# Modulation products from strips of 128 weight rows, four column blocks in the four column quarters of the TensorE array

## The edit

`mod_w` comes in strips: 128 rows by 2048 columns, 1 MB, 8 KB in a row. Each strip is one of the eight steps of four column blocks: four matmuls with 32 stationary columns (2 conditioning vectors, 30 columns of zeros) write to partitions 0, 32, 64 and 96 onwards of one PSUM bank, and eight strips complete it. VectorE adds the bias (and, where a scale is in it, one and the gain) on 128 partitions, straight from PSUM into `mod`, now 128 x 3 x 512. ScalarE's copies, the small transfers into `mod` and the memset of the gain are gone; bias and gain are loaded with more, smaller broadcasts. Buffers hold 8, 4, 6 and 6 strips of 1 MB where 3, 2, 3 and 3 blocks of 2 MB were held. `broadcast_row` reads 2 partitions instead of 4 or 8. The first norm's `h` lies in the tile `S` instead of a tile of its own.

```diff
@@ -99,8 +99,8 @@
     q, k = np.arange(SEQ).reshape(2, P), np.arange(SEQ)
     band = np.where(np.abs(q[:, :, None] - k[None, None, :]) <= 128, 0.0, -BIG).transpose(1, 0, 2)
     band = np.concatenate([np.zeros_like(band), band], axis=2)
-    one = np.zeros((40, 2), f)
-    one[2:4, 0], one[36:38, 1] = 1.0, 1.0
+    one = np.zeros((P, 2), f)
+    one[64:, 0], one[:64, 1] = 1.0, 1.0
     iota16 = np.tile(np.arange(16, dtype=f), (P, 1))
     out = dict(k_emb=emb, k_window=two_sided.reshape(2, P, 2 * HY_CH).transpose(1, 0, 2), k_dft=dft, k_masks=masks,
                k_pair=head_pair, k_rope=rope, k_rot=rot, k_swap=swap, k_band=band, k_iota=iota16, k_one=one,
@@ -296,27 +296,25 @@
         for dst, src in self.cond_rows:
             sp.dma_start(dst, src).then_inc(self.cond_in, 16)
         mod.first_loads(sp)
-        sp.wait_ge(self.zeroed, 1)
+        sp.wait_ge(self.zeroed, 2)
         for dst, src in self.wide:
             sp.dma_start(dst, src).then_inc(self.rows_in, 16)
-        mod.later_traffic(sp)
 
     def scalar(self, ac):
-        g, mod = self.g, self.mod
+        g = self.g
         ac.wait_ge(self.tp_done, 1)
-        ac.activation(g.cond[:], self.ps[:, DEPTH, 0:2 * KD].rearrange("p (w k) -> p k w", w=2), ACT.Sigmoid).then_inc(self.silu_done, 1)
+        ac.wait_ge(self.zeroed, 1)
+        ac.activation(g.cond[:, :, 0:2], self.ps[:, DEPTH, 0:2 * KD].rearrange("p (w k) -> p k w", w=2), ACT.Sigmoid).then_inc(self.silu_done, 1)
         ac.dma_start(g.X[:, 0:2, :], g.dram["ctx"][0].rearrange("(i p) d -> p i d", p=P)).then_inc(self.loaded, 16)
         ac.dma_start(g.X[:, 2:4, :], g.dram["x"][0].rearrange("(i p) d -> p i d", p=P)).then_inc(self.loaded, 16)
         for dst, name in self.consts:
             ac.dma_start(dst[:], g.dram[name]).then_inc(self.loaded, 16)
         for l in range(DEPTH):
             ac.dma_start(g.sink[:, l, :], g.dram["attn_sink"][l:l + 1, :].to_broadcast([P, AT_HQ])).then_inc(self.loaded, 16)
-        for n in range(mod.count):
-            mod.take(ac, n)
         yield
 
     def gpsimd(self, po):
-        self.mod.gain_ones(po)
+        po.memset(self.g.cond[:], 0.0).then_inc(self.zeroed, 1)
         po.memset(self.rows[:], 0.0).then_inc(self.zeroed, 1)
         po.memset(self.g.ones[:], 1.0)
 
@@ -336,7 +334,7 @@
         g, mod = self.g, self.mod
         step = chained(ve, self.v_done)
         ve.wait_ge(self.silu_done, 1)
-        (ve.tensor_tensor(g.cond[:], g.cond[:], self.ps[:, DEPTH, 0:2 * KD].rearrange("p (w k) -> p k w", w=2), ALU.mult)).then_inc(self.cond_done, 1)
+        (ve.tensor_tensor(g.cond[:, :, 0:2], g.cond[:, :, 0:2], self.ps[:, DEPTH, 0:2 * KD].rearrange("p (w k) -> p k w", w=2), ALU.mult)).then_inc(self.cond_done, 1)
         for l in range(DEPTH):
             ve.wait_ge(self.tp_done, 2 + l)
             step(ve.tensor_copy(g.par[:, l, :], self.ps[:, l, 0:P]))
@@ -345,95 +343,75 @@
             step(ve.tensor_scalar(g.omka[:, l, :], g.par[:, l, a:a + 2], -1.0, 1.0, ALU.mult, ALU.add))
         ve.wait_ge(self.loaded, 16 * (2 + len(self.consts) + DEPTH))
         step(ve.tensor_scalar(g.sink8[:], g.sink[:], float(AT_HD) ** 0.5, None, ALU.mult))
-        mod.finish(ve)
+        mod.finish(ve, 0)
         yield
 
 
 class Modulation(Stage):
 
 
-    def __init__(self, ph, l, which, buffers, bank=None):
+
+
+    COLS = 4 * BANK
+
+    def __init__(self, ph, l, which, buffers, banks=None):
         g = ph.g
         self.g, self.l, self.which, self.WB = g, l, which, buffers
-        self.ps, self.w = (bank if bank is not None else ph.psum("mod_ps", [P, BANK]))[0:2, :], ph.sb("mod_w", [P, buffers, KD, BANK])
-        self.first = (0, 2 * D // BANK)[which]
-        self.count = (2 * D // BANK, 4 * D // BANK)[which]
+        self.first, self.groups = ((0, 1), (1, 2))[which]
+        self.count = self.groups * KD
         self.steps = self.count + 1
-        self.rows = K = (4, 8)[which]
-        self.at = (0, 32)[which]
-        self.bias, self.gain = (ph.sb(n, [self.at + K, D])[self.at:self.at + K, :] for n in ("mod_bias", "mod_gain"))
-        self.pair = ph.sb("mod_pair", [2, 2, BANK])
-        self.out = g.mod[which]
+        self.ps = banks if banks is not None else ph.psum("mod_ps", [P, self.groups, BANK])
+        self.w, self.bias, self.gain = ph.sb("mod_w", [P, buffers, self.COLS]), ph.sb("mod_bias", [P, self.groups, BANK]), ph.sb("mod_gain", [P, BANK])
+        self.out = g.mod[:, self.first:self.first + self.groups, :]
+        self.scale = (slice(64, P), slice(0, 64))[which]
         self.landed = [ph.sem(f"mod_w_landed{b}") for b in range(self.WB)]
-        self.moved = [ph.sem(f"mod_moved{b}") for b in range(2)]
-        self.ones_set, self.rows_in, self.product_done, self.taken, self.finished = ph.sems(
-            "mod_ones_set", "mod_rows_in", "mod_product_done", "mod_taken", "mod_finished")
-
-    def gain_ones(self, eng):
-        eng.memset(self.gain, 1.0).then_inc(self.ones_set, 1)
+        self.rows_in, self.product_done, self.summed, self.finished = ph.sems("mod_rows_in", "mod_product_done", "mod_summed", "mod_finished")
 
     def load_rows(self, dma):
-        part = 0 if self.which == 0 else 2
-        for q in range(self.rows // 2):
-            src = self.g.dram["mod_b"][self.l:self.l + 1, (part + q) * D:(part + q + 1) * D]
-            dma.dma_start(self.bias[2 * q:2 * q + 2, :], src.to_broadcast([2, D])).then_inc(self.rows_in, 16)
-        r = (2, 4)[self.which]
-        dma.wait_ge(self.ones_set, 1)
-        dma.dma_start(self.gain[r:r + 2, :], self.g.dram[f"norm{self.which + 1}_g"][self.l:self.l + 1, :].to_broadcast([2, D])).then_inc(self.rows_in, 16)
+        for n in range(self.groups):
+            for q in range(4):
+                c = (self.first + n) * self.COLS + q * BANK
+                dma.dma_start(self.bias[32 * q:32 * q + 32, n, :], self.g.dram["mod_b"][self.l:self.l + 1, c:c + BANK].to_broadcast([32, BANK])).then_inc(self.rows_in, 16)
+        for half in range(2):
+            at = self.scale.start + 32 * half
+            src = self.g.dram[f"norm{self.which + 1}_g"][self.l:self.l + 1, half * BANK:(half + 1) * BANK]
+            dma.dma_start(self.gain[at:at + 32, :], src.to_broadcast([32, BANK])).then_inc(self.rows_in, 16)
 
     def load(self, dma, n):
         if n >= self.WB:
             dma.wait_ge(self.product_done, n - self.WB + 1)
-        wv = self.g.dram["mod_w"][self.l].rearrange("(k p) n -> p k n", p=P)
-        c = (self.first + n) * BANK
-        dma.dma_start(self.w[:, n % self.WB, :, :], wv[:, :, c:c + BANK]).then_inc(self.landed[n % self.WB], 16)
+        k, c = n % KD, (self.first + n // KD) * self.COLS
+        dma.dma_start(self.w[:, n % self.WB, :], self.g.dram["mod_w"][self.l][k * P:(k + 1) * P, c:c + self.COLS]).then_inc(self.landed[n % self.WB], 16)
 
     def product(self, pe, n):
         pe.wait_ge(self.landed[n % self.WB], 16 * (n // self.WB + 1))
-        if n:
-            pe.wait_ge(self.taken, n)
-        for k in range(KD):
-            mm = pe.matmul(self.ps, self.g.cond[:, k, :], self.w[:, n % self.WB, k, :], start=k == 0, stop=k == KD - 1)
+        k = n % KD
+        for q in range(4):
+            mm = pe.matmul(self.ps[32 * q:32 * q + 32, n // KD, :], self.g.cond[:, k, :], self.w[:, n % self.WB, q * BANK:(q + 1) * BANK],
+                           start=k == 0, stop=k == KD - 1)
         mm.then_inc(self.product_done, 1)
 
-    def take(self, ac, n):
-        ac.wait_ge(self.product_done, n + 1)
-        if n >= 2:
-            ac.wait_ge(self.moved[n % 2], 16 * (n // 2))
-        ac.activation(self.pair[:, n % 2, :], self.ps, ACT.Copy).then_inc(self.taken, 1)
-
-    def move(self, dma, n):
-        dma.wait_ge(self.taken, n + 1)
-        q, half = n // 2, n % 2
-        dma.dma_start(self.out[2 * q:2 * q + 2, half * BANK:(half + 1) * BANK], self.pair[:, n % 2, :]).then_inc(self.moved[n % 2], 16)
+    def finish(self, ve, n):
+        if n == 0:
+            ve.wait_ge(self.rows_in, 16 * (4 * self.groups + 2))
+        ve.wait_ge(self.product_done, KD * (n + 1))
+        if n == self.groups - 1:
+            ve.scalar_tensor_tensor(out=self.out[:, n, :], in0=self.ps[:, n, :], scalar=self.g.one[:, self.which:self.which + 1], in1=self.bias[:, n, :],
+                                    op0=ALU.add, op1=ALU.add).then_inc(self.summed, 1)
+            ve.wait_ge(self.summed, 1)
+            ve.tensor_tensor(self.out[self.scale, n, :], self.out[self.scale, n, :], self.gain[self.scale, :], ALU.mult).then_inc(self.finished, 1)
+        else:
+            ve.tensor_tensor(self.out[:, n, :], self.ps[:, n, :], self.bias[:, n, :], ALU.add).then_inc(self.finished, 1)
 
     def first_loads(self, dma):
         for n in range(min(self.WB, self.count)):
             self.load(dma, n)
         self.load_rows(dma)
 
-    def later_traffic(self, dma):
-        for n in range(self.count):
-            self.move(dma, n)
-            if n + self.WB < self.count:
```

(49 more changed lines are left out.)

## The computation

```python
for i in range(DEPTH):                      # DEPTH = 2, D = 1024, mod_w (DEPTH, D, 6*D), float32
    sh1, sc1, g1, sh2, sc2, g2 = jnp.split((c_s @ mod_w[i] + mod_b[i])[:, None, :], 6, axis=-1)
    csh1, csc1, cg1, csh2, csc2, cg2 = jnp.split(cc_s @ mod_w[i] + mod_b[i], 6, axis=-1)
    hl = rmsnorm(xl, norm1_g[i]) * (1.0 + sc1) + sh1
    hc = rmsnorm(xc, norm1_g[i]) * (1.0 + csc1) + csh1
...
    # x += g1 * token_mixer(h); then h = rmsnorm(x, norm2_g) * (1 + sc2) + sh2; x += g2 * peer_ffn(h)
    # peer_ffn: every token sums 128 experts, rows of two tables gathered by index
```

## Baseline

| | before |
|---|---|
| time, median of 3 | 3452.35 us (3449.9 to 3464.69) |
| the profiled execution's own time | 3437.16 us |
| its span, granted TensorE clock | 3435.3 us, 0.864 |
| PE (TensorE) busy | 2573.9 us, 75% |
| DVE (VectorE) busy | 2078.1 us, 60% |
| POOL (GpSimd) busy | 1744.6 us, 51% |
| ACT (ScalarE) busy | 623.4 us, 18% |
| transfers | 951.85 MB, mean 277 GB/s |
| modulation products (L396) in the `mod_ps` bank | 256 passes, 116.6 us; 128 more inside attention, in the `expert_sum` bank |
| modulation weight transfers | 24 of 2048 KB, median 19.4 us from issue to landing |

### Its profile

One profiled execution on the slowest core, in us unless ns is written; L12 is line 12 of the kernel. 1 busy time (PEld: TensorE's weight loads), 2 busy tenths in 40 slices (PEclk: granted clock), 3 DMA queues, 4 the chain that ended last, 5 costly groups with the idle time before them and its releaser, 6 DMA issues. The chain is left out here.

```text
span 3435.3 us, 36246 instructions
## 1 busy us (share of the span) xinstructions
PE 2573.9 (75%) x12687; PEld 1393.5 (41%) x12687; DVE 2078.1 (60%) x4613; ACT 623.4 (18%) x1477; POOL 1744.6 (51%) x1562
## 2 busy tenths in 40 slices
PE   6976886669776987967777697787867766666676
PEld 3723663226443644522234353155554622222222
DVE  1224449876687874898566776322353698656564
ACT  1123211112123211121011221021331111100011
POOL 0000016776665764688777677500000367777775
PEclk8987987989887998998889898988578889889888
DMA  5340148999977988899999899932002689999998
GB/s 186 106 165 32 51 135 299 351 354 395 368 263 255 329 330 302 326 337 347 386 399 397 334 353 374 401 127 72 1 2 87 240 302 352 372 409 392 409 409 335
DMA packets 313482, 951.85 MB, mean 277 GB/s; under 512 B 27710, under 2 KB 86341, under 8 KB 312920
## 3 DMA queue, kind: packets, MB, share of 16 engines
q0 software_dynamic: 221184, 805.40, 62.3%
q1 hardware_dynamic: 90518, 141.47, 11.8%
q10 hardware_dynamic: 1602, 2.67, 0.2%
HBM read 948.30 MB, written 1.05 MB: 276 GB/s over the span
## 5 line engine op out<-in xcount | busy, mean ns | idle before, releaser
L1778 PE MATMUL expert_sum<-expert_rows,diag 128*128 128x512 f32 x2204 | 1226.4, 698 | 508.2 <-DMA expert_rows<-in_peer_v,experts 440.0
L1752 POOL DMA_INDIRECT expert_rows<-in_peer_u,experts x768 | 873.0, 1137 | 781.1 <-DVE experts L1634 410.7
L1752 POOL DMA_INDIRECT expert_rows<-in_peer_v,experts x768 | 861.9, 1122 | 313.6 <-issue 205.3
L1778 PEld LDWEIGHTS expert_sum<-expert_rows,diag 128*128 128x128 f32 x2204 | 443.7, 217 | 1174.8 <-DMA expert_rows<-in_peer_v,experts 710.2
L1823 DVE CUSTOM_DVE_ANT_0 expert_rows<-expert_rows,H 128x1024 f32<-128x1024 f32 x512 | 618.0, 1224 | 237.7 <-DMA expert_rows<-in_peer_u,experts 225.6
L1823 DVE CUSTOM_DVE_ANT_0 expert_rows<-expert_rows,mix 128x1024 f32<-128x1024 f32 x256 | 309.2, 1225 | 129.1 <-DMA expert_rows<-in_peer_u,experts 107.2
L1843 DVE SCALAR_TENSOR_TENSOR side_sum<-expert_rows,weight,side_sum 128x1024 f32<-128x1024 f32 x211 | 271.1, 1285 | 68.8 <-DMA expert_rows<-in_peer_v,experts 65.8
L592 PE MATMUL z_ps<-HT,w_in_ring 128*128 128x256 f32 x1184 | 266.8, 385 | 4.4 <-PEq L209 3.7
L1797 ACT ACTIVATE diag<-ident,weight 128x128 f32<-128x128 f32 x551 | 190.4, 391 | 397.4 <-DVE weight L1829 177.9
L592 PEld LDWEIGHTS z_ps<-HT,w_in_ring 128*128 128x128 f32 x1184 | 229.7, 194 | 52.3 <-issue 20.6
L1551 PE MATMUL query_ps<-HT,S 128*128 128x256 f32 x768 | 183.3, 397 | 27.1 <-DMA S<-in_peer_wq 23.3
(11 more groups left out here) (332 smaller groups left out, 2954.6 us busy)
## 6 DMA issues: line engine op xcount, KB each, us to landing
mod_w<-in_mod_w SPq DMA_DIRECT2D x24, 2048.0 KB, 19.4
w_in_ring<-in_w_in SPq DMA_DIRECT2D x25, 1536.0 KB, 10.3
S<-in_peer_wq SPq DMA_DIRECT2D x24, 1024.0 KB, 7.0
w_out<-in_w_out SPq DMA_DIRECT2D x12, 1024.0 KB, 9.2
expert_rows<-in_peer_u,experts POOLq DMA_INDIRECT x768, 6.6
expert_rows<-in_peer_v,experts POOLq DMA_INDIRECT x768, 6.6
dft<-in_k_dft SPq DMA_DIRECT2D x3, 1024.0 KB
cand<-in_peer_k SPq DMA_DIRECT2D x6, 512.0 KB, 9.9
```

What stands on the lines that cost most here:

```text
L1752: po.indirect_dma_start(out=self.ring[:, r.n % RING, :], out_offset=None, in_=g.tables[r.table], in_offset=bass.IndirectOffsetOnAxis(ap=se ...
L1778: mm = pe.matmul(self.acc[:, j, :], self.diag[:, v.rank % DIAGS, :], self.ring[:, v.n % RING, j * BANK:(j + 1) * BANK], start=first, stop= ...
```

## A guess before measuring

Overlapping column quarters were to relieve TensorE and leave transfers (399 GB/s) setting the pace; 15 (opening) + 36 (attention) + 10 (second layer's modulations) - 1 (finishing, bias rows) = 60 us less, so 3392 us, range 3362 to 3430 us.

## Timing with the edit

Run time went down by 2.9%.

| | before | after |
|---|---|---|
| time, median | 3455.45 us (3449.9 to 3464.69, 4 runs) | 3354.63 us (3350.72 to 3361.95, 4 runs) |
| the profiled execution's own time | 3437.16 us | 3357.82 us |
| span, granted TensorE clock | 3435.3 us, 0.864 | 3356.0 us, 0.856 |
| PE busy | 2573.9 us | 2439.6 us |

The ratio is 0.9708, 95% interval [0.9678, 0.9738]: 101 us less, faster. The forecast was 3392 us with 3362 as its lower end; the direction was right and the gain was larger than the range allowed.

What follows compares the result with a forecast made beforehand.

Steps and rivals of the forecast that it cites:

- The forecast of 60 us: Whole kernel: 15 (opening) + 36 (first-layer attention) + 10 (second-layer modulations) - 1 (finishing, bias rows) = 60 us less, so 3392 us.
- The cost of a strip: Modulation products: passes writing different column quarters overlap, so a 1 MB strip costs about 1.0 to 1.3 us instead of 3.5.
- Attention in the first layer: First-layer attention with modulation products on in-order TensorE: 85 us become 52, some 3 us less for first arrival; 36 us less.
- the interleaving: First-layer attention: 46 us of TensorE work and 42 us of transfers at 399 GB/s interleave and take 52 us.
- The opening phase: First modulation, weights plus tokens and constants: transfers set the pace, 28 us plus start and tail about 37; 15 us less.
- The two modulation phases of the second layer: Beside the expert rows, transfers already full; TensorE's relief is worth only the tails, some 10 us together.
- The stretch shown for the forecast: Second-layer modulation beside expert rows: the profile rows cited for transfers being already full (1.04, 401 GB/s).
- The strongest way to a slower kernel: Modulation passes: quarters do not overlap, each pass takes 0.6 us instead of 0.43; about 3472 us; slower given 0.04.

## Afterwards

### Why the forecast had the right direction and too small a gain

The main cause of the gain is TensorE's overlap of the four column quarters. With the four matmuls of every strip made to start at column 0, all else kept, the kernel took 3411.86 us instead of 3354.63, which is 57 of the 101 us; the three stretches that have strips and got shorter by the change account for 54. Eight float32 passes of 512 columns took 1.06 us in four column quarters and 3.86 to 3.92 us with a common first column. With the overlap of the norms' broadcasts undone too the kernel took 3416.7 us, 0.9891 of the kernel before: the smaller strips, the deeper buffers and the finishing from PSUM are worth the other 1.1%, together.

The forecast of 60 us had this mechanism right. What failed are sizes in its sum: attention was put at 36 us and gave 46.5, the second layer's modulations at 10 and gave 16, the opening at 15 and gave 9.9, and the broadcasts of the modulation rows, counted as nothing, overlap as well.

**The cost of a strip (forecast 1.0 to 1.3 us instead of 3.5): right at the full clock.** It was 1.06 us in attention where the granted clock is 1.00 (2.4 GHz), and 1.94 us in attention's first two strips, where it is 0.50 (1.2 GHz), as in the opening. The Trainium skill's page "TensorE: Matmul & The Clock Gate", in its part "Packing small matmuls — row/col tiling", says that matmuls whose outputs lie in distinct 32-column groups run concurrently, and gives 2.38 times for three tiles; this case's trace agrees, with more for four tiles in float32: 3.3 times against half a block of the kernel before (7.03 / 2 = 3.52 us) and 3.6 times against the run with a common first column (3.86 us).

**Attention in the first layer (forecast 36 us less): right mechanism, term too small.** It became 46.5 us shorter, in the stretch from attention's first weight transfer to the end of RWKV. The step that failed is the interleaving: 46 us of TensorE work and 42 us of transfers were taken as 52 us. From the first product to the last attention row it took 42.26 us, against 84.72 before, and the last two strips ended 1.8 us later, while VectorE and ScalarE were at attention's rows. The first product came 5.15 us after the first issue instead of 8.08, and the tail behind the last attention row shrank by 1.11 us. So 42.46 + 2.93 + 1.11 = 46.5 us. TensorE had 42.3 us of work, not 46, and it was done in 44.1 us, with the transfers at 363 GB/s in the same time: almost nothing was lost between strips. That the four 1 MB buffers are the reason was not tested alone. With the overlap undone 37.5 of the 46.5 us came back; about 5 of these may come from the wider weights of that run, by an estimate from 3.86 us for its eight passes against 3.52 before the change. The other 9 us are there in that run too: its first product comes 3.2 us sooner after the issue than before the change, its stretch from there to the last attention row is 4.1 us shorter (80.7 against 84.7), and its tail 1.8 us; what causes each was not taken apart.

**The opening phase (forecast 15 us less): too large.** It became 9.9 us shorter. That transfers would set the pace was right (TensorE waited for each of the eight strips), and the overlap was worth only 1.4 us here. What was missed is that the phase needs some thirty parameter rows as well, which SyncE issues behind the weights: products over at 33.55 us, their transposes at 38.60. With these loads issued earlier by ScalarE the next phase began in one run at 36.88 us instead of 42.20, which is the 15 us of the forecast.

**The two modulation phases of the second layer (forecast 10 us together): too small, and unlike each other.** The first, with transfers full from end to end, took 100.6 us before and 100.5 after: nothing, as the reading of a full transfer queue says. The second took 140.3 and then 124.2 us, 16.1 less, of which 15.3 came back with the overlap undone. The stretch shown for the forecast, 2140 to 2200 us, was full of transfers, and the forecast took it for the whole phase. The first 100 us of the phase were full (399 GB/s from 2125 to 2225 us), but in its end the transfers were far from full before (window, length, busy of PE, PEld, DVE, ACT, POOL, clock, DMA share, GB/s):
```profile
2225.00:2265.00 40.00, 29.48 (x67) 8.47 (x65) 11.30 (x9) 4.09 (x11) 3.56 (x3) 0.97 0.40 155
```
and TensorE, in the timeline of the kernel before, had products and expert sums in line, with short waits:
```profile
2233.49 7.03 PE L396 MATMUL mod_ps<-mod_w,cond 128*2 128x512 f32 x16 [2.72 <-DMA mod_w<-in_mod_w]
2241.58 3.67 PE L1778 MATMUL expert_sum<-expert_rows,diag 128*128 128x512 f32 x8 [1.06 <-ACT diag L1797]
2245.18 7.03 PE L396 MATMUL mod_ps<-mod_w,cond 128*2 128x512 f32 x16
```
In the changed kernel TensorE goes from strip to expert sum in the same way, but each strip is short, and the transfers ran at 315 GB/s over the last 40 us of the phase, against 155 before:
```profile
2177.00 1.06 PE L390 MATMUL mod_ps<-mod_w,cond 128*32 128x512 f32 x8
2178.00 1.98 PE L1750 MATMUL expert_sum<-expert_rows,diag 128*128 128x512 f32 x4
2179.91 1.06 PE L390 MATMUL mod_ps<-mod_w,cond 128*32 128x512 f32 x8
```

**A term that the forecast left out: the broadcasts.** It counted the new `broadcast_row` as nothing. But the modulation rows now lie at partitions 0, 32, 64 and 96, so the four matmuls of a norm's broadcast read four different row quarters, and they overlap as well. In the first norm of the kernel before they took 7.16 us, with 4 rows of one row quarter, and VectorE waited for them; after, 2.09 us, and VectorE waits for none. Before:
```profile
52.12 7.16 PE L462 MATMUL mod_bc<-mod,ident 4*128 4x512 f32 x8 [4.98 <-PEq L209]
...
59.32 1.28 DVE L519 SCALAR_TENSOR_TENSOR h_rows<-X,mean_square,mod_bc 128x1024 f32<-128x1024 f32 x1 [3.33 <-PE mod_bc L462]
```
With the broadcasts spread over all 128 partitions four stretches without gathers took 9.4 us more, and 15.8 us of waits came back in the whole trace. The time of that kernel, 3367.39 us, is 13 us above the changed kernel's, but its interval is too wide to show it alone. With the overlap of the strips undone in both kernels, the same edit cost 3.5 us in these stretches and 16.1 us of waits. So the term is a few microseconds, of the 13.9 us by which the four stretches shrank.

**The strongest way to a slower kernel (no overlap, 0.6 us a pass, 3472 us): did not come.** Even with the overlap taken away the kernel was 1.2% faster than before, 0.988 [0.984, 0.992], with 0.48 us a pass (3.86 / 8) and weights wider than the changed kernel's.

**The sum.** The stretches without gathers and the last modulation phase shrank by 9.9 + 5.1 + 46.5 + 1.7 + 16.1 + 4.6 + 2.5 = 86 us. The rest of the program runs beside gathers and was 7 us longer in this pair of traces. The last of the stretches with gathers took from 768.8 to 791.4 us in six traces of kernels that differ in it by a few broadcasts at most. The profiled execution of the kernel before was also a quick one (3437.16 us against a median of 3455.45). So 86 us are placed, the medians say 101, and the remaining 15 are not assigned to a place: they are of the size by which gather stretches vary, and no run here tells whether part of them is a gain.

### What to carry to other kernels

A matmul with a few stationary columns cost TensorE about as much as a full one (0.44 us a pass with 2 columns, 0.46 with 128), and it held up what stood behind it in program order; when four independent ones are put side by side in column quarters, or four with few rows in row quarters, the cost fell to about a third here, and what stands behind them gained it. Before judging a phase by its busiest window, read its last 40 us: a phase whose transfers are full for 100 us and run at 155 GB/s for the last 40, with TensorE's products in line, can still gain in its end (16 us here). And when a phase's main work shrinks, look for the small loads that stand behind it in the queue.

### What the runs showed of the hardware that was not expected

- Column quarters in float32: 1.06 us for eight passes of 512 columns, 3.86 without, and full-array matmuls right before and after a strip cost little to switch to: the next one starts 1.00 us after the strip's first pass, and a second strip in a row adds 0.86 us (1.92 for two), so by these numbers the switch costs 0.14 us at most (an estimate).
- Row quarters with 2 partitions each: 2.09 us for eight passes at a granted clock of 0.50, against 7.16 with 4 partitions of one row quarter at the same clock. Right after a stretch of dense products the eight passes in row quarters took 1.14 us.
- TensorE worked in bursts of 1.94 us in the opening, with idle gaps of 0.9 to 2.1 us between them, and no burst got faster; in attention, at a granted clock of 0.50, the first strips took 1.94 us too, and 1.06 us from 186 us on, where the granted clock is 1.00. The clock's column shows 1.00 in the opening as well, though its passes are as long as those at 0.50, so the length of the passes is the better sign there.
- Eight transfers of 1 MB with rows of 8 KB were issued in 4.32 us, three of 2 MB with rows of 2 KB in 8.16 us. The length of the rows does not set this alone: two of the same 2 MB transfers at 190.23 us took 1.00 us to issue, and single ones after 208 us 0.40 us each.
